# A merge stage computed with features on partitions, and a corner copy moved ahead of the next base inverse

## The diff under test

The gate products and the branch projections take 128 weight columns as the stationary operand and all 256 tokens as the moving one, two feature blocks to a bank, so that their results have features on partitions. The token scale `rstd` is then a row along the free axis: a copy `rr_d` of the existing row tile `rr` is made once a layer, and the clamp of the gates becomes a multiply by that row and a maximum, two instructions for each bank where one did both. The sum of the gated projections goes straight into `mT`; the 16 turns of the merged rows and their copies are left out. The output product goes into banks 4 to 7 instead of 0 to 3, and its steps are ordered by k in three parts (0 to 3, 4 and 5, 6 and 7), each part for all four units. The turns of x for the next stage use banks 0 to 3. In the heads `corner_U(n)` stands ahead of `base_inverse(n + 1)`.

```diff
+        rr_d = wk(6, 0.5)
...
-                transpose16(blk(x), 4 * l, ("x_added", 4 * l - 2, 2) if l > 0 else None, 4)
+                transpose16(blk(x), 3 * l, ("x_added", 4 * l - 2, 2) if l > 0 else None, 4 if l == 0 else 0)
...
-                def gate_part(g, kind, t, parts):
-                    w = w_wait(l, 16 + 4 * g + kind)
-                    for k in parts:
-                        mm = pe.matmul(pb[GATE_BANKS[kind][t]][:, :], hT[:, k, t * P:(t + 1) * P], w[:, k, :],
-                                       start=(k == 0), stop=(k == KC - 1))
-                    if parts[-1] == KC - 1:
-                        mm.then_inc(s(f"merge_ps{t}"), 1)
+                def feature_pair(bank, w, src, j, b):
+
+                    c = (2 * j + b) * P
+                    return product(pb[bank][:, b * S:(b + 1) * S], lambda k: w[:, k, c:c + P], lambda k: src[:, k, :])
+
+                def gate_part(g, kind, j, b):
+                    mm = feature_pair(GATE_BANKS[kind][j], w_wait(l, 16 + 4 * g + kind), hT, j, b)
+                    if b == 1:
+                        mm.then_inc(s(f"merge_ps{j}"), 1)
...
-                        for t in range(NT):
+                        for j in range(2):
                             if g == 1:
-                                pe.wait_ge(s("merged"), 4 * l + 1 + t)
-                            product(pb[2 * kind + t][:, :], lambda k: src[:, k, t * P:(t + 1) * P],
-                                    lambda k: w[:, k, :]).then_inc(s(f"merge_ps{t}"), 1)
-                transpose16(blk(qb), 4 * l + 3, ("merged", 4 * l + 3, 1), 4)
-                for u in range(4):
-                    t, g = divmod(u, 2)
-                    w = w_wait(l, 24 + g)
-                    product(pb[u][:, :], lambda k: mT[:, k, t * P:(t + 1) * P], lambda k: w[:, k, :]).then_inc(s("xo_ps"), 1)
+                                pe.wait_ge(s("merged"), 4 * l + 1 + j)
+                            feature_pair(2 * kind + j, w, src, j, 0)
+                            feature_pair(2 * kind + j, w, src, j, 1).then_inc(s(f"merge_ps{j}"), 1)
+                for parts, ready in ((range(0, 4), 2), (range(4, 6), 3), (range(6, 8), 4)):
+                    pe.wait_ge(s("merged"), 4 * l + ready)
+                    for u in range(4):
+                        t, g = divmod(u, 2)
+                        w = w_wait(l, 24 + g)
+                        if parts[0] == 0:
+                            pe.wait_ge(s("gates_low"), 4 * l + 3 + u % 2)
+                        for k in parts:
+                            mm = pe.matmul(pb[4 + u][:, :], mT[:, k, t * P:(t + 1) * P], w[:, k, :], start=(k == 0), stop=(k == KC - 1))
+                        if parts[-1] == KC - 1:
+                            mm.then_inc(s("xo_ps"), 1)
...
+                dve.wait_ge(s("qk_unit"), 8 * (l + 1))
+                in_layer.do(dve.tensor_copy(rr_d, rr))
                 invert_base(0, 4)
...
+                    corner_U(n)
                     if n + 1 < H:
                         base_inverse(n + 1)
-                    corner_U(n)
-                    if n + 1 < H:
                         base_turn(n + 1)
...
-                    dve.tensor_scalar(mg[2 * t], pb[GATE_BANKS[0][t]][:, :], rstd[:, t:t + 1], -40.0, ALU.mult, ALU.max)
-                    dve.tensor_scalar(mg[2 * t + 1], pb[GATE_BANKS[1][t]][:, :], rstd[:, t:t + 1], -40.0, ALU.mult, ALU.max).then_inc(s("gates_low"), 1)
...
+                        in_layer.do(dve.tensor_tensor(mg[2 * j + m].rearrange("p (b c) -> p b c", b=2),
+                                                      pb[GATE_BANKS[m][j]][:, :].rearrange("p (b c) -> p b c", b=2),
+                                                      rr_d.unsqueeze(1).broadcast_to([P, 2, S]), ALU.mult))
                     in_layer.fence()
+                    for m in range(2):
+                        ins = dve.tensor_scalar(mg[2 * j + m], mg[2 * j + m], -40.0, None, ALU.max)
+                    ins.then_inc(s("gates_low"), 1)
...
-                    dve.tensor_tensor(qb[:, t, g * NB:(g + 1) * NB], mg[2 * t], mg[2 * t + 1], ALU.add).then_inc(s("merged"), 1)
+                    k = 4 * g + 2 * j
+                    dve.tensor_tensor(mT[:, k:k + 2, :], mg[2 * j].rearrange("p (b c) -> p b c", b=2),
+                                      mg[2 * j + 1].rearrange("p (b c) -> p b c", b=2), ALU.add).then_inc(s("merged"), 1)
```

More of the change, by code:

```diff
@@ L857, in _ @@
                     attention_out(n)
-                def gate_part(g, kind, t, parts):
-                    w = w_wait(l, 16 + 4 * g + kind)
-                    for k in parts:
-                        mm = pe.matmul(pb[GATE_BANKS[kind][t]][:, :], hT[:, k, t * P:(t + 1) * P], w[:, k, :],
-                                       start=(k == 0), stop=(k == KC - 1))
-                    if parts[-1] == KC - 1:
-                        mm.then_inc(s(f"merge_ps{t}"), 1)
-                gate_part(0, 0, 0, range(0, 4))
+                def feature_pair(bank, w, src, j, b):
[5 more added lines that the diff above has]
+                        mm.then_inc(s(f"merge_ps{j}"), 1)
+                gate_part(0, 0, 0, 0)
                 chunk_state(H - 1)
-                gate_part(0, 0, 0, range(4, 8))
+                gate_part(0, 0, 0, 1)
                 chunk_ws(H - 1)
-                gate_part(0, 0, 1, range(0, 4))
+                gate_part(0, 0, 1, 0)
                 chunk_out(H - 1)
-                gate_part(0, 0, 1, range(4, 8))
+                gate_part(0, 0, 1, 1)
                 pe.wait_ge(s("at_y"), hb + H)
-                gate_part(0, 1, 0, range(8))
+                gate_part(0, 1, 0, 0)
+                gate_part(0, 1, 0, 1)
                 pe.wait_ge(s("gd_osum"), hb + H)
-                gate_part(0, 1, 1, range(8))
+                gate_part(0, 1, 1, 0)
+                gate_part(0, 1, 1, 1)
                 pe.wait_ge(s("z_gated"), l * 8 + 6)
-                transpose16(lambda t, k: ya[:, k, t, :], 4 * l + 1)
+                transpose16(lambda t, k: ya[:, k, t, :], 3 * l + 1)
                 pe.wait_ge(s("z_gated"), l * 8 + 8)
-                transpose16(blk(qb), 4 * l + 2)
+                transpose16(blk(qb), 3 * l + 2)
                 for g in range(2):
@@ L886, in _ @@
                         for kind in range(2):
-                            for t in range(NT):
-                                pe.wait_ge(s("gates_low"), 4 * l + 1 + t)
-                                gate_part(1, kind, t, range(8))
+                            for j in range(2):
+                                pe.wait_ge(s("gates_low"), 4 * l + 1 + j)
+                                gate_part(1, kind, j, 0)
+                                gate_part(1, kind, j, 1)
                     for kind in range(2):
@@ L892, in _ @@
                         src = (yaT, ybT)[kind]
-                        for t in range(NT):
+                        for j in range(2):
                             if g == 1:
-                                pe.wait_ge(s("merged"), 4 * l + 1 + t)
-                            product(pb[2 * kind + t][:, :], lambda k: src[:, k, t * P:(t + 1) * P],
-                                    lambda k: w[:, k, :]).then_inc(s(f"merge_ps{t}"), 1)
-                transpose16(blk(qb), 4 * l + 3, ("merged", 4 * l + 3, 1), 4)
-                for u in range(4):
-                    t, g = divmod(u, 2)
-                    w = w_wait(l, 24 + g)
-                    product(pb[u][:, :], lambda k: mT[:, k, t * P:(t + 1) * P], lambda k: w[:, k, :]).then_inc(s("xo_ps"), 1)
-            transpose16(blk(x), 8, ("x_added", 4 * DEPTH - 2, 2), 4)
+                                pe.wait_ge(s("merged"), 4 * l + 1 + j)
[12 more added lines that the diff above has]
+                            mm.then_inc(s("xo_ps"), 1)
+            transpose16(blk(x), 6, ("x_added", 4 * DEPTH - 2, 2))
             def z2_part(i, parts):
@@ L1042, in _ @@
                 mix_out(u, range(7, 8))
-            transpose16(blk(x), 9, ("x_mixed", 2, 2))
+            transpose16(blk(x), 7, ("x_mixed", 2, 2))
             pe.wait_ge(s("ffn_in"), 16 * 2)
@@ L1184, in _ @@
             pe.wait_ge(s("x_moe"), 4)
-            transpose16(blk(x), 10, None, 4, lambda: ple_rows(3))
+            transpose16(blk(x), 8, None, 4, lambda: ple_rows(3))
             for u, (t, g, c, n) in enumerate(PLE_UNITS):
@@ L1252, in _ @@
                 hb = l * H
-                copies16(4 * l, lambda k: (hT[:, k, :], vec[:, l * KC + V_NORM + k:l * KC + V_NORM + k + 1]), 4)
+                copies16(3 * l, lambda k: (hT[:, k, :], vec[:, l * KC + V_NORM + k:l * KC + V_NORM + k + 1]), 4 if l == 0 else 0)
                 in_layer.fence()
@@ L1456, in _ @@
                 gate_exps(0, 0)
-                copies16(4 * l + 1, lambda k: (yaT[:, k, :], 1.0))
-                copies16(4 * l + 2, lambda k: (ybT[:, k, :], 1.0))
+                copies16(3 * l + 1, lambda k: (yaT[:, k, :], 1.0))
```

(43 more changed lines are left out.)

## The computation

```python
for l in range(DEPTH):                     # DEPTH = 2, x is 256 tokens x 1024
    h = rmsnorm(x, norm_w[l])
    proj = h @ w_in[l]                     # gate_a and gate_b are 1024 columns each of it
    y_a = gated_delta_branch(...)          # 8 heads, each with inverses of 128 x 128 triangles
    y_b = diff_attention_branch(...)       # 8 heads
    merged = (jax.nn.sigmoid(gate_a) * (y_a @ w_pa[l])
              + jax.nn.sigmoid(gate_b) * (y_b @ w_pb[l]))
    x = x + merged @ w_out[l]
```

## Baseline

| | |
|---|---|
| time, median of 3 (lowest, highest) | 2101.09 us (2094.48, 2101.41) |
| profiled execution: its own time, its span | 2098.96 us, 2097.1 us |
| TensorE busy | 1998.7 us, 95% of the span |
| VectorE busy, ScalarE busy | 718.5 us (34%), 449.7 us (21%) |
| chain that ended last, by engine | PE 76%, DMA 17%, DVE 5%, issue 1%, ACT 1% |
| merge stage of layer 0, first gate product to last addition to x | about 358 to 509 us from the span's start |

### One profiled run, no edit

One profiled execution on the slowest core, in us unless ns is written; L12 is line 12 of the kernel. 1 busy time (PEld: TensorE's weight loads), 2 busy tenths in 40 slices (PEclk: granted clock), 3 DMA queues, 4 the chain that ended last, 5 costly groups with the idle time before them and its releaser, 6 DMA issues.

```text
span 2097.1 us, 25009 instructions
## 1 busy us (share of the span) xinstructions
PE 1998.7 (95%) x9842; PEld 975.3 (47%) x9842; DVE 718.5 (34%) x2021; ACT 449.7 (21%) x1121; POOL 100.7 (5%) x84
## 2 busy tenths in 40 slices
PE   7999999999999999999997999999999999999998
PEld 6754666445865566544463333333333333333334
DVE  4659565212768566211143111111111111111112
ACT  2151554211042355210121000000000000000003
POOL 0031220000022111000000000000000000000000
PEclk9999999999999999999997999999999999999999
DMA  6643212343543311344817999999999999999992
GB/s 216 258 142 121 82 41 81 120 160 121 191 171 121 115 48 41 120 160 174 306 53 320 385 428 428 429 428 428 430 428 428 429 428 428 429 429 427 429 426 110
DMA packets 103072, 551.21 MB, mean 263 GB/s; under 512 B 9005, under 2 KB 13521, under 8 KB 77906
## 3 DMA queue, kind: packets, MB, share of 16 engines
q1 hardware_dynamic: 101138, 549.57, 65.1%
q10 hardware_dynamic: 1856, 0.57, 0.1%
HBM read 546.90 MB, written 3.21 MB: 262 GB/s over the span
## 4 chain that ended last, share of the span: by engine, by line
PE 76%; DMA 17%; DVE 5%; issue 1%; ACT 1%; SPq 0%; DVEq 0%; ACTq 0%
PE bank L569 26%; PE bank L1117 13%; DMA ring<-w_gate_up_dram 8%; DMA region<-w_gate_up_dram 8%; PE bank L1143 7%; PE bank L862 5%; PE bank L915 3%; PE bank L688 3%; PE bank L1075 2%; PE bank L1061 2%; PE bank L999 1%; PE bank L1109 1%; PE bank L772 1%; PE bank L828 1%; PE bank L795 1%
## 5 line engine op out<-in xcount | busy, mean ns | idle before, releaser
L1117 PE MATMUL bank<-ring,region 128*64 128x512 f32 x1280 | 288.1, 599 | 16.1 <-DMA ring<-w_gate_up_dram 16.1
L2208 DVE TENSOR_SCALAR region<-bank 128x512 f32<-128x512 f32 x32 | 22.1, 692 | 721.8 <-PE bank L1117 721.8
L569 PE MATMUL bank<-ring,hT 128*128 128x512 f32 (+1 forms) x464 | 194.8, 577 | 0.0
L1117 PEld LDWEIGHTS bank<-ring,region 128*64 128x64 f32 x1280 | 87.9, 137 | 214.4 <-issue 176.5
L1117 PE MATMUL bank<-region 128*64 128x512 f32 x768 | 172.2, 595 | 13.5 <-DMA region<-w_gate_up_dram 13.5
L569 PE MATMUL bank<-ring,region 128*128 128x512 f32 x400 | 175.3, 598 | 4.5 <-ACT region L1209 4.5
L569 PE MATMUL bank<-hT,ring 128*128 128x256 f32 x768 | 170.5, 384 | 3.1 <-DMA ring<-w_in_dram 3.1
L569 PEld LDWEIGHTS bank<-hT,ring 128*128 128x128 f32 x768 | 146.7, 192 | 25.2 <-issue 5.0
L1143 PE MATMUL bank<-ring,region 128*64 128x512 f32 x640 | 142.6, 595 | 10.5 <-DVE region L2218 6.9
L569 PEld LDWEIGHTS bank<-ring,hT 128*128 128x128 f32 x464 | 87.5, 190 | 99.9 <-issue 98.5
L1560 ACT ACTIVATE region<-region 128x512 f32<-128x512 f32 x32 | 20.2, 630 | 522.2 <-DVE region L2208 522.2
(11 more groups left out here) (353 smaller groups left out, 2187.7 us busy)
## 6 DMA issues: line engine op xcount, KB each, us to landing
ring<-w_gate_up_dram SPq DMA_DIRECT2D x80, 2048.0 KB, 31.0
region<-w_gate_up_dram SPq DMA_DIRECT2D x48, 2048.0 KB, 32.3
ring<-w_in_dram SPq DMA_DIRECT2D x44, 2048.0 KB, 7.8
ring<-w_down_dram SPq DMA_DIRECT2D x40, 2048.0 KB, 35.3
region<-w_down_dram SPq DMA_DIRECT2D x24, 2048.0 KB, 35.3
ring<-w_out_dram SPq DMA_DIRECT2D x5, 2048.0 KB, 8.3
ring<-rows_scratch SPq DMA_DIRECT2D x4, 2048.0 KB, 9.6
ring<-w_pa_dram SPq DMA_DIRECT2D x4, 2048.0 KB, 7.8
```

What stands on the lines that cost most here:

```text
L569: mm = pe.matmul(dst, lhs(k), w(k), start=(k == 0), stop=(k == n_k - 1))
L1117: mm = pe.matmul(pb[g][hf * 64:(hf + 1) * 64, :], XT[:, 2 * (j % 2) + kk, j // 2, :], wj[:, kk, c:c + NB], start=False, stop=(j == 3 and k ...
L2208: dve.tensor_scalar(gm, pb[0][:, :], 7.0, None, ALU.min).then_inc(s("g_clamped"), 1)
```

## On the chip

Run time stayed within half a per cent, down by 0.36%.

| | kernel before | changed kernel |
|---|---|---|
| time, median (lowest, highest), runs | 2095.29 us (2092.20, 2101.55), 12 | 2087.09 us (2086.40, 2093.02), 12 |
| ratio, 95% interval | | 0.9964, 0.9952 to 0.9976 |
| profiled execution, its span | 2098.96 us, 2097.1 us | 2091.99 us, 2090.1 us |
| mean granted clock of that execution | 0.991 | 0.990 |
| TensorE busy | 1998.7 us | 1994.8 us |

The ratio says 0.36% faster, which is 7.5 us of 2095.29 (5.0 to 10.1). The two spans differ by 7.0 us. The median of before has moved as well: the three runs known ahead of the prediction gave 2101.09, twelve give 2095.29.

The account below looks back on a forecast made before the run. TensorE was taken to bound the kernel where the change acts, through back-to-back matrix products broken only by waits for VectorE or ScalarE. The terms -8.6 + 1.2 + 1.5 gave -5.9 us, so 2095 us, range 2089 to 2101.

Parts of the forecast that it names:

- That both breaks go, 8.6 us: Between last projection and output product, in each layer: 4.3 us of merging, turning and copying goes, about 8.6 us in all.
- That products with 256 moving columns give back 1.2 us: Products with 256 instead of 512 moving columns: 0.15 us more for each of four stretches a layer, 1.2 us in all.
- That the heads stay as they are, corner moved or not: In the heads nothing changes: products with U already start without idle time before them, so the corner was there in time.
- That layer 1's first tile comes late, for 1.5 us: Layer 1's opening only: w_out's slot is released later, so the first tile arrives late, a new wait of about 1.5 us.
- That -8.6, 1.2 and 1.5 are the whole sum, -5.9 us: Whole kernel: breaks removed, 256-column cost and tile wait sum to -5.9 us; extra gate work and row-scale copy fall into idle time.
- The time and the range, 2095 us in 2089 to 2101: Whole kernel: -5.9 us gives 2095 us, range 2089 to 2101; expert weights behind start earlier by the same amount.
- The slower end, 2103 us: Base inverse and turn hold up sixteen heads by 0.5 us each, and the late tile costs 4 us: 2103 us.
- Within 0.5% as the likeliest: Whole kernel's time: chance 0.86 of staying within 0.5%, against 0.10 faster by over 0.5% and 0.04 slower.

## Review

### Why the prediction was right and where it was wrong

The change makes the kernel 0.36% faster (0.24 to 0.48%), and 0.29% (0.18 to 0.40%) when timed again. The main cause is that a break in TensorE's chain is gone: it stood between the last projection and the output product, once in each layer, 4.3 us long, while VectorE merged the last gated rows (2.1 us), TensorE turned them, and ScalarE and VectorE copied them (2.2 us). In the changed kernel the output product starts 4.3 us earlier in both layers. With the output product made to wait for all four merges again, but without turns, 2.1 us came back in each layer. At full clock, that is span times mean granted clock, the kernel went from 2077.3 us to 2071.8, and when timed again from 2077.8 to 2071.0.

*That both breaks go, 8.6 us.* Right: 4.30 and 4.31 us in the trace.

*That products with 256 moving columns give back 1.2 us.* Right: 83.12 us for the three stretches of a layer's merge stage that took 82.66 and 82.65 before, and 0.2 us in the gate products ahead of them, 1.2 us in all.

*That the heads stay as they are, corner moved or not.* Right: with the corner alone moved, a head took 18.61 us as before, and the time at full clock was 0.3 us off, within its scatter.

*That layer 1's first tile comes late, for 1.5 us.* The mechanism was right, the size was not. The third unit of the output product, which frees the tile's slot, is now done 1.7 us before the end instead of 6.9, and TensorE waited 1.4 us for the tile. But behind that idle time the granted clock stood at 0.54 and 0.61, and the 32 records that followed took 8.81 us instead of 7.10, so the opening of layer 1 came 3.1 us later, twice the forecast. With the slot released two units before the end, both parts were gone in the trace: 11.8 us from the output product's end to the end of those records, as before the change. In the kernel before, with only that release moved to the end, the time at full clock rose by 3.5 us.

*That -8.6, 1.2 and 1.5 are the whole sum, -5.9 us.* Here a term was missing, put at nothing without a reason: the break that goes had cost more than its length. Behind it the clock fell to half in layer 1 of the profiled execution, and the output product took 29.40 us against 27.72 in layer 0, 1.7 us; and even at full clock its start behind a break cost 0.2 us in each layer (27.72 against the 27.5 that it takes now). With TensorE kept busy through most of the same break by two extra product steps, and nothing else changed, the clock stayed at 1.00 there and the kernel was 0.15% faster (0.06 to 0.24%), a part of which may be chance, since single runs of one kernel differ by some 5 us with no change in it. The row with 29.40 us was in the chain of waits before the change and was not weighed. The two clock terms, 1.7 us lost in the opening and 1.7 us won at the break, cancelled in the profiled pair, and another 0.7 us of its 7.0 arose in the kernel's first products, which the change leaves alone. That the sum came close is in part luck.

*The time and the range, 2095 us in 2089 to 2101.* Outside: 2087.09 us, 8.1 under the forecast 2095.2. The failed step is "so 2095 us", the level that the difference was taken off: 2101.09 us, a median of three runs. Those runs were 2094.48, 2101.09 and 2101.41, so they already spanned 7 us, more than the forecast change. Twelve runs of the same kernel have a median of 2095.29, and that is 5.8 of the 8.1 us; from there the same sum gives 2089.4, inside the range. The other 2.3 us are the difference itself, -5.9 forecast against -8.2 between the medians (-7.5 by the ratio, -10.1 to -5.0), where the terms behind the break were left out. The kernel's runs lie in two groups, with means of about 2094.5 and 2099.8 us, and the median of three came from the upper one. In the profiles such a difference shows in the opening of the experts, from about 1100 to 1160 us: it took about 6 us longer in the six profiles with a mean granted clock of 0.85 around it than in the two with 0.92. That this parts the runs without a profile too is not shown.

*The slower end, 2103 us.* Its sum is wrong: 2101.1 - 8.6 + 1.2 + 8 + 4 is 2105.7. Neither of its two causes came at that size, 0.0 us a head and 3.1 us in the opening.

*Within 0.5% as the likeliest.* Right, at 0.36%.

### What to carry to other kernels

When a product is reordered so that its units finish together, look at everything that was counted off one early unit: here a weight slot was released 5.2 us later relative to the end, and the next layer's first tile became the thing waited for. An idle break of TensorE is to be priced with what the clock does behind it, which is read from the same product in another layer: 29.40 against 27.72 us was the sign. And a difference of 0.3% is to be set against the scatter of the runs (here 0.3 to 0.5% for one kernel) before a time is named; where the times fall into groups, compare within a group.

### What the runs showed of the hardware

- The largest loss by the clock that differs between profiles lies at the opening of the experts. From 1090 to 1180 us the mean granted clock was 0.85 in six profiles and 0.92 in two, and the stretch from the end of layer 1's output product took 169.1 to 169.7 us in the six and 163.4 in the two.
- Breaks alike in code and length are not followed by the same clock. Behind the 4.3 us break, the granted clock fell in layer 1 but not in layer 0 of the kernel before; in layer 0 but not in layer 1 of the run with the late slot; and in both with the corner alone moved. Where it fell, the output product took 29.3 to 29.4 us, else 27.7.
- Two 512-column product steps of 0.86 us were placed in idle stretches of 1.23 and 1.12 us; the clock read 1.00 behind both breaks of the one profiled execution, and over twelve runs the mean clock was 0.9934 against 0.9918.
- The time of one kernel goes with its mean granted clock: of 31 runs of the kernel before, the eight at 0.989 took 2101.4 us in the mean, the eight at 0.992 took 2095.1, and the three at 0.995 took 2092.7.
- A 2 MB tile landed 7.8 us after its issue in the changed kernel, and 9.6 us when its slot was released together with the next tile's. Whether the second transfer took bandwidth from it was not tried by itself.
